# Squares for a norm bound on VectorE instead of GpSimd, and a later load of the flag

## The diff under test

The 24 squares are recorded for VectorE, one at a time, inside `put_pieces`: when neither the side work of the epilogues nor the convolution's chain has an operation that fits, the next square is taken if it ends within `room`. `squares_of`, which recorded them for GpSimd up to a time, goes. What is left of them at the last unit before FORK is recorded there. The load of the flag, which was recorded at the first unit after the flag's operation, is now recorded at the first unit at which the flag's estimated end is over 0.5 us before the estimated times of TensorE and ScalarE, or else at the last unit before FORK.

```diff
-            def squares_of(until):
-
-                while pieces and not kq_left and (pieces[0][0] < 2 or pieces[0][0] - 2 in normed) and p.now["pool"] < until:
-                    i, t = pieces.pop(0)
-                    what, h, kd = NORMS[i]
-                    src = KT[h][:, kd * 2048 + t * 512:kd * 2048 + (t + 1) * 512] if what == "k" else QT[h][:, t * 512:(t + 1) * 512]
-                    name = ("KT", h, kd, t) if what == "k" else ("QT", h, t)
-                    p.op("pool", (lambda e, i=i, t=t, src=src: e.tensor_tensor(out=sq[i % 2][:, t * 512:(t + 1) * 512], in0=src, in1=src, op=ALU.mult)),
-                         reads=[name], writes=[("sq", i % 2, t)], t=1.35)
-                    if t == 3:
-                        fill.q.insert(min(1, len(fill.q)), norm_tile(i))
+            def squares_ready():
+                return bool(pieces) and not kq_left and (pieces[0][0] < 2 or pieces[0][0] - 2 in normed)
+
+            def square_name():
+                what, h, kd = NORMS[pieces[0][0]]
+                return ("KT", h, kd, pieces[0][1]) if what == "k" else ("QT", h, pieces[0][1])
+
+            def square_one():
+
+                name = square_name()
+                i, t = pieces.pop(0)
+                what, h, kd = NORMS[i]
+                src = KT[h][:, kd * 2048 + t * 512:kd * 2048 + (t + 1) * 512] if what == "k" else QT[h][:, t * 512:(t + 1) * 512]
+                p.op("dve", (lambda e: e.tensor_tensor(out=sq[i % 2][:, t * 512:(t + 1) * 512], in0=src, in1=src, op=ALU.mult)),
+                     reads=[name], writes=[("sq", i % 2, t)], t=0.42)
+                if t == 3:
+                    fill.q.insert(min(1, len(fill.q)), norm_tile(i))
...
                     else:
-                        break
+                        if not (n + 1 < FORK and squares_ready() and max(now["dve"], p.when([square_name()])) + 0.42 <= room):
+                            break
+                        square_one()
...
                 if n + 1 == FORK:
                     while not way:
-                        squares_of(1.0e9)
+                        while squares_ready():
+                            square_one()
                         fill.step()
                         run_hot()
                     load_way()
                     p.mark()
                     rest_work = sum(work[n + 1:])
                 elif n < FORK:
-                    squares_of(now["pe"] + 0.6)
-                    if way:
+                    if way and p.when([("way",)]) < min(now["pe"], now["act"]) - 0.5:
                         load_way()
```

## What the kernel has to compute

```python
h = rms_norm(x, g_pre)
q, k, v, z_a, cb, cc, cx, z_c, ga, gc = jnp.split(h @ w_in, idx, axis=-1)
s = einsum(q, k) * scale - slopes * dist                # causal; slopes 2**-2, 2**-4, 2**-6, 2**-8
p = softmax(s)                                          # two maps of each head
a = p[:, :, 0] - lam * p[:, :, 1]
o = rms_norm(a @ v, subln_gain) * (1.0 - lam_init)
y_attn = (o * silu(z_a)) @ w_attn_o
u = causal_depthwise_conv(cc * cx, conv_w)
y_conv = ((cb * u) * silu(z_c)) @ w_conv_o
y = sigmoid(ga + b_a) * y_attn + sigmoid(gc + b_c) * y_conv
out = x + rms_norm(y @ w_out, g_post)
```

## The kernel as it stood

| | |
|---|---|
| time, median of 3 runs | 770.78 us (769.44 to 771.03) |
| the profiled execution: its own time | 770.28 us |
| its span on the slowest core, core 4 | 768.7 us (other cores from 763.4 us) |
| mean granted TensorE clock, by core | 0.986 to 0.991 |
| TensorE busy | 710.5 us (92%) |
| VectorE busy | 367.9 us (48%) |
| ScalarE busy | 377.3 us (49%) |
| GpSimd busy | 151.9 us (20%) |
| chain that ended last | TensorE 81%, VectorE 9%, issue 6%, ScalarE 3% |

### One profiled run, no edit

How to read it: one execution, slowest core, us unless ns; L and a number is a source line. 1 busy time by engine, 2 the same in 40 slices (tenths; PEclk the granted TensorE clock), 3 DMA queues, 4 the chain that set the end, 5 groups by cost and what they waited for, 6 DMA issues and landing times.

```text
span 768.7 us, 15203 instructions; the slowest of 8 cores (763.4 to 768.7 us)
## 1 busy us (share of the span) xinstructions
PE 710.5 (92%) x5290; PEld 379.3 (49%) x5370; DVE 367.9 (48%) x829; ACT 377.3 (49%) x552; POOL 151.9 (20%) x165
## 2 busy tenths in 40 slices
PE   4799999998898999999999889999999999999995
PEld 2354444445564555565656555654444444444442
DVE  3666454322564556564656664766422222222444
ACT  2446545355654666676766666763222222223433
POOL 1100000105520101010100110001323332321663
PEclk9999999998998999999999999999999999999998
DMA  8978973810000110011100101002852222200796
GB/s 194 236 198 194 244 178 73 132 32 2 2 2 29 29 17 14 2 15 15 30 1 3 29 2 28 3 2 56 135 126 41 42 42 42 41 1 1 233 306 232
DMA packets 39684, 57.68 MB, mean 75 GB/s; under 512 B 23825, under 2 KB 24209, under 8 KB 39346
## 3 DMA queue, kind: packets, MB, share of 16 engines
q1 hardware_dynamic: 31682, 39.58, 18.6%
q0 software_dynamic: 7776, 16.78, 14.2%
q10 hardware_dynamic: 144, 0.26, 0.1%
HBM read 59.76 MB, written 8.39 MB: 89 GB/s over the span
## 4 chain that ended last, share of the span: by engine, by line
PE 81%; DVE 9%; issue 6%; ACT 3%; DMA 1%; DVEq 0%; SPq 0%; ACTq 0%
PE psum L1438 14%; PE psum L826 12%; PE psum L728 11%; PE psum L1164 10%; PE psum L714 8%; PE psum L1491 7%; PE psum L1445 7%; PE psum L1104 6%; PE psum L861 3%; ACT arena L1133 3%; DVE arena L1204 1%; DVE arena L1209 1%; DVE arena L1001 1%; PE psum L691 1%; DMA arena<-gpre 1%
## 5 line engine op out<-in xcount | busy, mean ns | idle before, releaser
L1133 ACT ACTIVATE arena<-psum 128x1024 bf16<-128x1024 f32 (+3 forms) x259 | 218.9, 902 | 110.8 <-PE psum L1104 107.3
L1164 PE MATMUL psum<-arena 128*128 128x130 bf16 x1780 | 134.4, 223 | 5.2 <-DVE arena L1209 2.3
L1164 PEld LDWEIGHTS psum<-arena 128*128 128x128 bf16 x1780 | 105.7, 99 | 54.3 <-issue 47.5
L826 PE MATMUL psum<-arena 128*128 128x512 bf16 x469 | 116.4, 384 | 13.3 <-ACT arena L1133 5.9
L1438 PE MATMUL psum<-arena 128*128 128x512 bf16 x504 | 115.2, 379 | 0.4
L1450 ACT ACTIVATE arena<-psum,arena 128x512 f32<-128x512 f32 x64 | 44.0, 687 | 120.4 <-PE psum L1438 120.4
L1454 DVE SCALAR_TENSOR_TENSOR arena<-arena,psum 128x512 f32<-128x512 f32 x64 | 43.9, 687 | 117.4 <-PE psum L1445 117.4
L728 PE MATMUL psum<-arena 128*128 128x512 bf16 x375 | 87.2, 379 | 0.4
L1438 PEld LDWEIGHTS psum<-arena 128*128 128x128 bf16 x512 | 50.1, 98 | 60.2
L1104 PE MATMUL psum<-arena 64*128 64x512 bf16 (+3 forms) x568 | 73.2, 338 | 6.9 <-ACT arena L1133 4.3
L826 PEld LDWEIGHTS psum<-arena 128*128 128x128 bf16 x512 | 47.3, 99 | 58.2 <-issue 14.8
(11 more groups left out here) (101 smaller groups left out, 620.7 us busy)
## 6 DMA issues: line engine op xcount, KB each, us to landing
arena<-x_perm SPq DMA_DIRECT2D x48, 512.0 KB, 6.1
arena<-w_chunk POOLq DMA_DIRECT2D x40, 256.0 KB, 5.3
out_own<-arena SPq DMA_DIRECT2D x15, 512.0 KB, 4.7
arena<-w_y POOLq DMA_DIRECT2D x8, 256.0 KB, 6.2
arena<-wo_r POOLq DMA_DIRECT2D x1, 2048.0 KB, 21.1
arena<-w_wide POOLq DMA_DIRECT2D x4, 256.0 KB, 10.8
arena<-w_wide POOLq DMA_DIRECT2D x1, 1024.0 KB, 11.6
arena<-gpost SPq DMA_DIRECT2D x1, 512.0 KB, 3.8
```

Of the source, the lines that this page charges most:

```text
L826: p.op("pe", (lambda e: e.matmul(bank(bk), lhsT=lhs(kc), rhs=rhs(kc), start=(kc == 0), stop=(kc == n - 1))), reads=rd, writes=[("bank", bk)])
L1133: p.op("act", (lambda e, a0=a0, a1=a1, c0=c0, c1=c1, bias=bias: e.activation(out=PT[sl][:, a0:a1, c0 * 128:c1 * 128], in_=psum[:, a0:a1, c ...
L1164: p.op("pe", (lambda e, kd=kd, m=m, cb=cb, acc=acc, first=first, vj=vj: e.matmul(acc, lhsT=PT[sl][:, 2 * kd + m, cb * 128:(cb + 1) * 128], ...
```

## A guess before measuring

TensorE, busy 92% of the span, bounds the kernel. Stalls of 0.92 and 1.5 us plus up to 5.4 us of clock give 7.8 us at most; 5.5 us taken, so 765.3 us, between 760.5 and 770.0 us.

## On the chip

New time over old: 0.9896, so faster.

The changed kernel takes 762.04 us (761.66 to 762.74) beside 770.37 us (769.44 to 771.03) of the kernel before: a ratio of 0.9896, 95% interval 0.9878 to 0.9914, 8.3 us faster. The profiled execution took 762.12 us; the span of its slowest core, now core 0, is 760.5 us, the other cores from 754.2 us. The granted clock lies between 0.989 and 0.997. In some executions one die ran disturbed, at a lower clock (one of eight of the kernel before beside the first four experiments, one of five with a quarter of the squares alone, three of five of the last experiment), and the times given are medians of the others.

The account below looks back on a forecast made before the run.

Parts of the forecast that it names:

- Contention on VectorE reaches TensorE through the filler bank: 176 to 236 us: GpSimd's squares slow VectorE (minimum 1.35 against 0.43 us), delaying TensorE through its one filler bank.
- The flag's stall and its clock drop: TensorE stood 1.96 us until the flag was written at 235.10 us; 1.5 us of stall, 2.4 us of clock.
- The sum: Around both stalls, 0.92 us, some 1.5 us and up to 5.4 us of clock; 5.5 us taken, giving 765.3 us.
- the stated most: Upper limit of the gain from both stalls and the clock behind them: 7.8 us.
- the stalls: TensorE's waits before the norm matmuls and at the flag: at least 0.92 us and some 1.5 us saved.
- the clock: Lower granted clock over 180 to 190 and 230 to 240 us: 3.0 and 2.4 us, up to 5.4 us regained.
- one slowed operation: VectorE's 128x512 minimum beside GpSimd's squares, which ran over by 0.92 us, counted as the first saving.
- the first stall: TensorE's 2.28 us wait for VectorE before the norm matmuls; at least 0.92 us of it was to go.
- On all cores alike: The 5.5 us gain was to come on every core, since all run this code.
- The price on VectorE: VectorE gets 24 squares of 0.43 us, about 10.3 us, spread over some 60 us in which it is half idle.
- The way to the other side: Squares delay VectorE's evictions or mask minimum, about ten stalls and a clock drop: 7 us lost, 772.5 us; slower, chance 0.11.

Follow-up runs that it names:

- the first four experiments: Squares moved, flag loaded at once: 762.83 us; kernel before, flag deferred: 763.80; changed kernel plus idle GpSimd squares: 767.42; kernel before, quarter-size GpSimd squares: 766.27.
- the last experiment: Kernel before with GpSimd squaring only the first 128 of each piece's 512 columns and the flag's load deferred: 760.65 and 760.86 us beside 770.03 us.

## Review

### Why the prediction was right

The main cause of the gain is that the squares left GpSimd: with the squares on VectorE and the flag still loaded at once the kernel took 762.8 us beside 770.8 us, nearly the whole gain, which is 8.3 us for both edits. This one move takes away two costs. The first is the contention of GpSimd's squares with VectorE's operations. It is shown in both directions: idle squares on GpSimd beside the changed kernel, with the other engines' order unchanged, cost 5.4 us (767.4 us), and squares on GpSimd shortened to a quarter in the old order gave 4.5 us back (766.3 us). The second is the stall for the flag, which the move doesn't end but makes cheap, as the flag is ready 34 us earlier, at a place where TensorE waits anyhow. The other edit reaches this second cost by itself: with the squares still on GpSimd, the deferred load alone took 763.8 us, some 6.4 us off. So the gains of the two edits overlap and can't be added.

- **Contention on VectorE reaches TensorE through the filler bank.** Right. The forecast took VectorE's mask minimum, slow beside the squares, and a 2.28 us wait of the norm matmuls for VectorE as its signs. The minimum now takes 0.42 us in place of 1.35 us, the product of the attention gate with its gain 0.68 in place of 1.52 us, and the norm matmuls don't wait; with a quarter of the squares in the old order their wait was 0.85 us.
- **The flag's stall and its clock drop.** Right for the kernel before: deferring the load alone, by one unit and not by the several of the forecast, gave some 6.4 us, against 1.5 us of stall and 2.4 us of clock in the forecast. But the two gains were added up as if they were independent, and here they aren't. Once the squares are on VectorE, loading the flag at once stalls TensorE for 4.33 us at the first epilogue, and yet costs 0.8 us of the metric by the medians and 2.1 us at the last epilogue, averaged over the cores. TensorE waits and loses clock there in the changed kernel too, and one convolution tile is put off until later.
- **The sum.** 765.3 us were forecast, between 760.5 and 770.0 us, and 762.0 us measured. Direction and range held; the likeliest gain, 5.5 us, was too small, and even the stated most, 7.8 us, was passed. The mis-sized terms are the stalls, put at 0.92 + 1.5 us, and the clock, put at 5.4 us at most. Between 176 and 250 us the waits of TensorE fell from 10.6 to 4.4 us, 6.2 us, and the mean granted clock rose from 0.88 to 0.98, 7.4 us (the slowest core of each). The forecast counted one slowed operation, where each of some eight operations beside the squares ran long; the first stall went whole, 2.28 us, a wait of 1.2 us behind a slowed eviction went too, and one of 1.1 us just behind the flag's.
- **On all cores alike.** Not so for the clock. From 176 to 250 us it was 0.88 on two cores of the kernel before and 0.93 to 0.95 on the others, so the slowest core, which sets the time, got back 7.4 us and the average core 5 us.
- **What was given back was not forecast.** On the slowest core the fourth epilogue comes 13.4 us earlier, the last 8.4 us: two more convolution tiles (3.4 us on a core without a further drop) are left for later, and on the slowest core the clock drops once more behind the fourth epilogue (0.83 from 310 to 320 us), which goes with 1.6 us. That the time stayed within the range is in part luck, since larger savings than forecast met this loss.
- **The price on VectorE.** 0.43 us a square was forecast, 0.42 us measured. They were not spread over 60 us but done within 15 us, in time that VectorE had free.
- **The way to the other side.** Squares on VectorE might have delayed its evictions and lost 7 us. It did not occur: between 176 and 250 us no wait of TensorE is put down to a square, and the longest left there is 1.05 us, at an epilogue.

### What to carry to other kernels

An engine that is 20% busy and off the critical path can still set the pace, if its instructions slow another engine's: compare the mean time of one operation with and without the neighbour before moving work to the idle one. A flag that all engines load costs what stands at the place where they wait for it; move it behind their time, or to a place where they wait anyhow (6.4 us in a dense stretch, 2 us at most at the first epilogue). And read a gain at milestones of the program as well as at its end, since a scheduler that is early in one stretch may have left work for the next.

### What the runs showed of the hardware

GpSimd's squares slow VectorE's, both 128x512 from SBUF: with idle squares on GpSimd beside the changed kernel, VectorE's took 1.25 us where alone they take 0.42 us, while GpSimd's took 1.04 us with them and without. Such a VectorE square began 0.06 us after a GpSimd square (179.83 and 179.77 us) and ended 0.28 us after it (181.09 and 180.81 us). In the kernel before, some GpSimd squares ran longer too, up to 1.48 us. VectorE's operations that read one input from PSUM were not slowed in the kernel before: a product of the attention gate took 0.69 us beside the squares, and a copy from PSUM 0.68 us. The Trainium skill, "SBUF — State Buffer", section "Who interferes with whom", says that a VectorE instruction with two SBUF inputs contends with a GpSimd instruction that reads SBUF, and that the later one is blocked outright. The VectorE square that ended only after the GpSimd square begun before it agrees, and so do the PSUM operations, which by that section don't contend. The order of the starts alone does not settle it, though: in the kernel before, the minimum of 1.35 us began 0.03 us ahead of one GpSimd square, while another was still running, and yet ended 0.28 us after it (182.08 and 181.80 us).

A stall of about 2 us was followed by several microseconds at the lower clock: after the 1.96 us at the flag the mean over 230 to 240 us was 0.76 and over the next 10 us 0.90, so that the clock cost more than the stall, 3.4 us on the slowest core and five others, 1.7 us on two. Shorter waits did not always do it: at the first epilogue of the changed kernel, with a wait of 1.05 us, the clock fell on four of eight cores with the same program, and with the early wait shortened from 2.28 to 0.85 us on three of eight.

From the end of the flag's last operation to TensorE's next matmul it took 0.80 us (235.10 to 235.90 us before; 202.81 to 203.61 us with the flag loaded at once), the same in both orders.
